# Pooling layer of a diffusion backbone: only the border tokens are pooled ahead of the second half's MLP

**Trace summary.** The page is one execution under the profiler, slowest core; times in us unless marked ns, Lnnn a source line. Parts: engine busy times, 40 slices in busy tenths (PEclk is TensorE's granted clock), DMA queues, the critical chain, the costliest instruction groups (busy, mean ns, idle before and its releaser), DMA issues.

```text
span 2838.7 us, 28216 instructions; the slowest of 8 cores (2821.9 to 2838.7 us)
## 1 busy us (share of the span) xinstructions
PE 2245.2 (79%) x9919; PEld 992.3 (35%) x10120; DVE 1674.4 (59%) x2043; ACT 1301.7 (46%) x1182; POOL 81.6 (3%) x152
## 2 busy tenths in 40 slices
PE   0555539999999999999999914999989944457995
PEld 0222214444444444444444401444434411122442
DVE  5699977634622665663476576634666658744124
ACT  1688856350322432661153234640356548865302
POOL 0000000000000000000000000000010000000000
PEclk9877769999999999999999956999999967778997
DMA  9520175656653232275564300456574311022441
GB/s 274 191 37 1 22 200 148 141 149 155 166 117 74 45 60 45 60 174 130 149 163 97 75 15 15 119 135 151 153 152 71 69 36 30 6 54 47 79 81 63
DMA packets 60778, 280.26 MB, mean 99 GB/s; under 512 B 13792, under 2 KB 13920, under 8 KB 39904
## 3 DMA queue, kind: packets, MB, share of 16 engines
q0 software_dynamic: 28480, 147.37, 28.6%
q1 hardware_dynamic: 32160, 131.09, 13.5%
HBM read 413.14 MB, written 12.65 MB: 150 GB/s over the span
## 4 chain that ended last, share of the span: by engine, by line
PE 63%; ACT 11%; DVE 10%; issue 10%; DMA 4%; SPq 2%; DVEq 0%; ACTq 0%; another core or an unknown queue 0%; POOLq 0%
PE ps L502 62%; DMA arena<-wmodT 2%; DVE arena L1171 2%; ACT arena L770 2%; DMA arena<-xT 1%; PE ps L514 1%; SPq L1716 1%; DVE arena L1294 1%; DVE arena L1177 1%; ACT arena L932 1%; DVE arena L1138 1%; ACT arena L782 1%; ACT arena L946 1%; ACT arena L949 1%; ACT arena L906 1%
## 5 line engine op out<-in xcount | busy, mean ns | idle before, releaser
L502 PE MATMUL ps<-arena 128*128 128x512 bf16 x9563 | 2181.8, 387 | 464.6 <-ACT arena L906 221.2
L502 PEld LDWEIGHTS ps<-arena 128*128 128x128 bf16 x9760 | 963.3, 99 | 1672.6 <-issue 573.7
L738 ACT ACTIVATE arena<-arena 128x1024 bf16<-128x1024 f32 x112 | 117.3, 1047 | 556.8 <-DVE arena L1138 556.8
L811 ACT ACTIVATE arena<-ps,arena 128x1024 bf16<-128x1024 f32 x224 | 247.9, 1109 | 268.1 <-PE ps L502 253.0
L1056 DVE SCALAR_TENSOR_TENSOR arena<-arena 128x1024 f32<-128x1024 f32 x192 | 232.7, 1221 | 226.1 <-DMA arena<-wmodT 225.9
L1138 DVE SCALAR_TENSOR_TENSOR arena<-ps,arena 128x1024 f32<-128x1024 f32 x112 | 143.4, 1283 | 359.0 <-PE ps L502 354.6
L1209 DVE TENSOR_TENSOR arena<-arena 128x1024 bf16<-128x1024 bf16 x224 | 153.8, 691 | 279.5 <-ACT arena L811 278.9
L737 ACT ACTIVATE arena<-arena 128x1024 bf16<-128x1024 f32 x64 | 67.4, 1054 | 210.6 <-DVE arena L1138 210.6
L1294 DVE SCALAR_TENSOR_TENSOR arena<-arena 128x1024 f32<-128x1024 f32 (+1 forms) x96 | 157.4, 1640 | 10.3
L770 ACT ACTIVATE arena<-arena 128x1024 bf16<-128x1024 f32 x88 | 104.8, 1232 | 90.7 <-DVE arena L1177 90.7
L1709 POOL DMA_DIRECT2D arena<-wstream x136 | 72.1, 530 | 2550.4 <-PE ps L502 2441.5
(11 more groups left out here) (144 smaller groups left out, 1081.4 us busy)
## 6 DMA issues: line engine op xcount, KB each, us to landing
arena<-wstream POOLq DMA_DIRECT2D x136, 1024.0 KB, 9.3
arena<-wmodT SPq DMA_DIRECT2D x148, 512.0 KB, 5.2
arena<-wmodT SPq DMA_DIRECT2D x11, 2048.0 KB, 19.9
arena<-xT SPq DMA_DIRECT2D x8, 1024.0 KB, 26.8
xsp<-arena SPq DMA_DIRECT2D x8, 1024.0 KB, 27.6
arena<-xsp SPq DMA_DIRECT2D x8, 1024.0 KB, 12.1
yT<-arena SPq DMA_DIRECT2D x8, 512.0 KB, 3.3
arena<-wgates POOLq DMA_DIRECT2D x2, 1024.0 KB, 12.5
```

The costliest lines, as they stand in the source:

```text
L502: ins = e.matmul(PS[p][:, b], lhsT=ws[i], rhs=xs[i][:, b], start=(i == 0), stop=(i == n - 1))
L738: e.activation(out=zs_of(ln, h, mo), in_=xa, func=AF.Square).then_inc(*zsq.up((ln, h, mo)))
L811: e.activation(out=HID[j], in_=PS[bank['up', l, h, j]], func=AF.Relu, bias=V('b1', l * 32 + j)).then_inc(*relu.up((l, h, j)))
```

**Old kernel.**

- median of three runs: 2851.61 us
- the profiled execution: 2840.24 us
- its span on the slowest core: 2838.7 us
- PE busy: 2245.2 us (79%)
- DVE busy: 1674.4 us (59%)
- ACT busy: 1301.7 us (46%)

**Task.**

```python
def pool_mixer(x, w, scale):
    ...
    for g, win in enumerate(POOL_WINDOWS):
        lo = jnp.clip(t - win // 2, 0, T)
        hi = jnp.clip(t + win - win // 2, 0, T)
        ...
        s = jnp.take(Sg, hi, axis=1) - jnp.take(Sg, lo, axis=1)
        cnt = (hi - lo).astype(jnp.float32)
        pooled.append(s / cnt[None, :, None])
    d = (jnp.concatenate(pooled, axis=-1) - xf).astype(x.dtype)
    y = jnp.einsum('btgc,gcd->btgd', d.reshape(bsz, T, N_POOL_GROUPS, POOL_GROUP), w)
    return y.reshape(bsz, T, D_MODEL) * scale
...
for i in range(DEPTH):
    mod = jax.nn.silu(cond) @ p['w_mod'][i] + p['b_mod'][i]
    sh1, sc1, g1, sh2, sc2, g2 = jnp.split(mod[:, None, :], 6, axis=-1)
    h = x * (1 + sc1) + sh1
    ...
    x = layer_norm(ALPHA * x + g1 * out, p['ln_g'][i, 0], p['ln_b'][i, 0])
    h = x * (1 + sc2) + sh2
    f = squared_relu_mlp(h, p['mlp_w1'][i], p['mlp_b1'][i], p['mlp_w2'][i], p['mlp_b2'][i])
    x = layer_norm(ALPHA * x + g2 * f, p['ln_g'][i, 1], p['ln_b'][i, 1])
```

**Change tried.** Only the 16 tokens next to the middle and the eight before it are modulated into a small tile of 24 columns for each chunk, and eight columns of half 1 are pooled from it, for all chunks at once. Out products and norm of half 1 follow at once. The pooling of half 0 moves beside the first 16 up units of half 1, its out products beside the first four down units, and its norm beside the last down units. The sums of squares for that norm are now added up on VectorE, with one matmul pair at the end. Buffers move: the pooling tiles go into the hidden tiles 20 and up, so relu 20 waits for the pooling's end. The modulation loads of layer 3 get another schedule over the up units, and the pool weights keep their ring slot until the fourth down unit.

```diff
-    NFA = 4 * PW + 24
-    HPA = [f32(REST + i * NFA * 4, NFA) for i in range(2)]
+    POOL_LO = HID_LO + 20 * 2048
+    HPA = [f32(POOL_LO + i * 16 * PW, 4 * PW) for i in range(2)]
...
     _w1 = [k for k in range(1, 26) if k % 3]
+    _w3 = [4, 7, 10, 13] + list(range(15, 28))
...
     def summed(ln, h):
-        return ln % 2 == 1 and (ln, h) != (3, 0)
+        return ln % 2 == 1 and (ln, h) != (3, 0) or (ln, h) == (4, 0)
...
# TensorE, out_proj
-            for h in HALVES[l]:
+            for h in (1,) if l == 2 else HALVES[l]:
...
# TensorE, mlp: in the loop over the down units
+                    if (l, h) == (2, 1):
+                        if mo < 4:
+                            pool_out(g0, 2 * mo)
+                            pool_out(g0, 2 * mo + 1)
+                        if mo == 3:
+                            give(g0, ('out', 2, 0, 7))
+                        if mo == 4:
+                            sum_stats(4, 0)
...
# ScalarE, up
+                if (l, h, j) == (2, 1, 20):
+                    e.wait_ge(*yrec.at((2, 7, 0)))
                 e.activation(out=HID[j], in_=PS[bank['up', l, h, j]], func=AF.Relu,
                              bias=V('b1', l * 32 + j)).then_inc(*relu.up((l, h, j)))
+                if (l, h) == (2, 1) and j < 16 and j % 2 == 0:
+                    pool_first(j // 2)
...
# ScalarE, down
+                if (ln, h) == (5, 1):
+                    if mo < 4:
+                        squares(4, 0, 2 * mo)
+                        squares(4, 0, 2 * mo + 1)
+                    if mo == 3:
+                        sums_out(4, 0)
+                    steps(side, (0, 0, 0, 0, 2, 2, 6, 0)[mo])
...
# ScalarE
+        def pool_first(c):
+            e.wait_ge(*pooled.at('zero'))
+            e.wait_ge(*hx.at((3, 0, c)))
+            if c >= 2:
+                e.wait_ge(*yrec.at((2, c - 2, 0)))
+            e.activation(out=segs(HPA[c % 2], PW)[:, :, 8:264], in_=segs(X[c][:, 0:HT], 256), func=AF.Identity,
+                         bias=modcol(2, 0, c), scale=der(2, 'op1', c)).then_inc(*hpool.up(c))
...
# VectorE, up
+                if (l, h) == (2, 1) and j < 16 and j % 2 == 1:
+                    pool_first(j // 2)
...
# VectorE, mlp: beside the down units
+                if l == 2:
+                    mods_in(3, ('w2', 1, mo), 0)
+                    if mo < 4:
+                        z_sum(4, 0, 2 * mo)
+                        z_sum(4, 0, 2 * mo + 1)
+                    steps(norms[1], (0, 0, 0, 0, 5, 8, 4, 1)[mo])
+                mods_in(l + 1, ('w2', 1, mo), 1 if l == 2 else None)
...
# VectorE; its pool_first(c) holds the pooling of chunk c of the first half as before, without the eight columns of half 1
+        def pool_border():
+            step = Steps('border')
+            he, n = segs(HE, 24), 8 * 24
...
+            for gr, w in enumerate(POOL_WINDOWS):
...
+                e.scalar_tensor_tensor(out=HALL[:, c2, HT:HT + 8], in0=segs(cur, 24)[:, c2, 8:16], scalar=1.0 / w,
+                                       in1=he[:, c2, 8:16], op0=ALU.mult, op1=ALU.subtract).then_inc(*yrec.up((2, 2 * gr, 1)))
```

More of the change, by code:

```diff
@@ L256, in y_of @@
             return b16(HID_LO + kc * 2048, HT)
-        if l == 2 and h == 1:
-            return H[kc][:, half(1)]
+        if l == 2:
+            return H[kc][:, half(h)]
         return b16(HID_LO + kc * 4096 + h * 2048, HT)
@@ L304, in zb_of @@
             return b16(HID_LO + (2 * (mo % 4) + k) * 4096 + 2048, HT)
+        if (ln, h) == (4, 0):
+            return H[mo if k else 1][:, half(0)]
+        if (ln, h) == (5, 1) and not k:
+            return H[3][:, half(1)]
         return H[2 * (mo % 4) + k][:, half(h)]
@@ L344, in build @@
     HPB, PAB, PBB = (f32(EXT_LO + i * 2 * PW * 4, 2 * PW) for i in range(3))
-    NFA = 4 * PW + 24
-    HPA = [f32(REST + i * NFA * 4, NFA) for i in range(2)]
-    PAA, PBA = f32(REST + 2 * NFA * 4, NFA), f32(REST + 3 * NFA * 4, NFA)
+    POOL_LO = HID_LO + 20 * 2048
+    HPA = [f32(POOL_LO + i * 16 * PW, 4 * PW) for i in range(2)]
+    PAA, PBA = f32(POOL_LO + 32 * PW, 4 * PW), f32(POOL_LO + 48 * PW, 4 * PW)
+    HE, PAE, PBE = (f32(POOL_LO + 64 * PW + i * 768, 8 * 24) for i in range(3))
+    HALL, XALL = b16(H_LO, C * T).rearrange("p (c t) -> p c t", t=T), f32(H_LO, C * HT).rearrange("p (c t) -> p c t", t=HT)
     HALVES = [(1, 0)] * 3 + [(0,)]
@@ L354, in build @@
     _w1 = [k for k in range(1, 26) if k % 3]
+    _w3 = [4, 7, 10, 13] + list(range(15, 28))
     for _l in range(1, DEPTH):
         _n = 0
-        for _ph, _slots in ((('w1', 1), range(8, 25) if _l == 1 else _w1), (('w2', 1), [k // 2 for k in range(14)]),
+        for _ph, _slots in ((('w1', 1), range(8, 25) if _l == 1 else _w1 if _l == 2 else _w3), (('w2', 1), [k // 2 for k in range(14)]),
                             (('w1', 0), _w1)):
@@ L414, in summed, with like_sums @@
     def summed(ln, h):
-        return ln % 2 == 1 and (ln, h) != (3, 0)
+        return ln % 2 == 1 and (ln, h) != (3, 0) or (ln, h) == (4, 0)
     def sums_of(ln, h):
-        return (f32(XB[6], HT), f32(XB[7], HT)) if (ln, h) == (5, 0) else (MEAN, RSTD)
+        if (ln, h) == (5, 0):
+            return f32(XB[6], HT), f32(XB[7], HT)
+        if (ln, h) == (5, 1):
+            return XALL[:, 2:6:2, 512:1024], XALL[:, 0:7:6, 512:1024]
+        return MEAN, RSTD
+    def like_sums(ln, h, ap):
+        return segs(ap, 512) if (ln, h) == (5, 1) else ap
     norm_order = [(ln, h) for ln in range(2 * DEPTH) for h in HALVES[ln // 2]]
@@ L549, in out_proj @@
                 g = take('pool')
-                R = RING[slot[g]]
                 gs = [g]
@@ L554, in out_proj @@
                 gs = [take('k8', name), take('k8', name)]
-            for h in HALVES[l]:
+            for h in (1,) if l == 2 else HALVES[l]:
                 for mo in range(C):
                     if kinds[l] == 2:
-                        gr, mi = mo // 2, mo % 2
-                        ks = (gr * 2, gr * 2 + 1)
-                        ws = [R[:, k * 256 + mi * P:k * 256 + (mi + 1) * P] for k in ks]
+                        ks, ws = pool_weights(gs[0], mo)
                     else:
@@ L570, in out_proj, with pool_weights, pool_out, mlp @@
                         give(gs[mo // 4], ('out', l, h, mo))
-            if len(gs) == 1:
-                give(gs[0], ('out', l, 0, 7))
-            if l == DEPTH - 1:
+            if l >= 2:
                 flush()
-        def mlp(l):
+            return gs[0]
+        def pool_weights(g, mo):
+            gr, mi = mo // 2, mo % 2
+            ks = (gr * 2, gr * 2 + 1)
+            return ks, [RING[slot[g]][:, k * 256 + mi * P:k * 256 + (mi + 1) * P] for k in ks]
+        def pool_out(g, mo):
+            ks, ws = pool_weights(g, mo)
+            unit(('out', 2, 0, mo), ws, [y_of(2, k, 0) for k in ks], (z, (4, 0, mo)), [yrec.at((2, k, 0)) for k in ks])
+        def mlp(l, g0):
             for h in HALVES[l]:
@@ L722, in tensor @@
                 lru_both(2, take('bd'))
-            out_proj(l)
-            mlp(l)
+            mlp(l, out_proj(l))
     def scalar(e):
@@ L730, in squares @@
             e.wait_ge(*z.at((ln, h, mo)))
+            if (ln, h) == (4, 0):
+                e.wait_ge(*mm.at(('out', 2, 0, mo | 1)))
             if summed(ln, h):
@@ L743, in sums_out @@
             e.wait_ge(*acc.at((ln, h, 7, 's')))
-            e.activation(out=zb_of(ln, h, 0), in_=S, func=AF.Copy)
+            e.activation(out=like_sums(ln, h, zb_of(ln, h, 0)), in_=S, func=AF.Copy)
             e.wait_ge(*acc.at((ln, h, 7, 'q')))
-            e.activation(out=zs_of(ln, h, 0), in_=Q, func=AF.Copy).then_inc(*zsq.up((ln, h, 'sum')))
+            e.activation(out=like_sums(ln, h, zs_of(ln, h, 0)), in_=Q, func=AF.Copy).then_inc(*zsq.up((ln, h, 'sum')))
         def norm(ln, h):
@@ L801, in out_proj @@
                 norms.append(norm(ln, h))
+            if l == 2:
+                steps(norms[0], 10)
+                norms.append(None)
             return norms
@@ L848, in down @@
                 squares(ln, h, mo)
-                if side is not None:
+                if (ln, h) == (5, 1):
+                    if mo < 4:
[4 more added lines that the diff above has]
+                    steps(side, (0, 0, 0, 0, 2, 2, 6, 0)[mo])
+                elif side is not None:
                     steps(side, 2)
@@ L872, in mlp @@
             run_out(norms[0])
-            run_out(norms[1])
-            down(2 * l + 1, 1)
+            if l == 2:
+                norms[1] = norm(4, 0)
+                down(5, 1, norms[1])
+            else:
+                run_out(norms[1])
+                down(2 * l + 1, 1)
             lnB = norm(2 * l + 1, 1)
-            up(l, 0, None, lnB)
+            up(l, 0, norms[1], lnB)
             down(2 * l + 1, 0, lnB)
@@ L984, in sconv, with pool_border @@
             run_out(side)
-        def pool(l, side):
+        def pool_border(side):
+            he = segs(HE, 24)
+            e.wait_ge(*mm.at(('down', 1, 0, 7)))
```

(111 more changed lines are left out.)

**Predicted.** VectorE was taken to bound the kernel where the change acts. Gain 73 us, less 8 for matmuls, 4 for low clock and 14 for waits, leaves 47: from about 2845 to 2798 us, range 2775 to 2832.

**Effect.** Faster: a run takes 1.2% less time than it did.

The changed kernel takes 0.9882 of the time of the kernel before, with a 95% interval of 0.9848 to 0.9916: about 34 us less of some 2845 us. It took 2805.88 and 2804.27 us; runs in which one die ran at a lower clock than the other are left out on both sides. The profiled execution took 2805.88 us, with a span of 2804.3 us on its slowest core.

A forecast was written before the change was run, and what follows sets the result against it.

The forecast's parts named there:

- The gain: Ahead of the second half's up units: first unit near 1715 us, ending near 1718 instead of 1792, about 73 us less.
- The low clock at the start: At the first up units of the second half: they may start at the low clock, charged at 4 us.
- The return on the way: From the up units to layer 2's last norm sums: 8 us for matmuls and 14 us for waits come back.
- The moved matmuls: Between down units: the first half's eight out products, 32 matmuls of about 0.22 us, 8 us with the sums' matmuls.
- the 14 us for waits: At the down units: 14 us charged for waiting for squares and for the late norm of the first half.
- VectorE falls some 20 us behind: Beside 16 up units: pooling, squarings and modulation products put VectorE some 20 us behind; 13 modulation products are bunched after.
- The 53.4 us: VectorE's waits for modulation loads in the kernel before, 13 in all, cited for the bunched modulation products.
- the three residual sums in each down unit: On VectorE beside the down units: the engine that falls behind carries three residual sums per unit; no separate size.
- The way to the other side: Pool weights hold one of three slots until the fourth down unit; eleven groups wait 7 us each: no gain, 2855 us.

**Why the prediction was right, and where its terms were off.**

The prediction was 2798 us with a range of 2775 to 2832, within 2% as the likeliest case; the runs took 2804 to 2806 us, 1.2% less than the kernel before. The main cause of the measured outcome is that the first half's pooling no longer stands ahead of the up units, which start 71.5 us earlier, and that 32.9 us of this, nearly half, are given back by the end of layer 2. Unless said otherwise, the numbers here are means over the eight cores of a profiled execution, and "the way" is the stretch from the start of the up units to the sums of layer 2's last norm.

- The gain, forecast at 73 us for the earlier start of the up units: the traces show 154.0 - 82.5 = 71.5 us. With the pooling alone put back, the up units started 59.6 us later. So the pooling is 59.6 of the 71.5 us; the other 12 came with the rest of the change, above all the first half's out products, squares and norm, which also left the place ahead of the up units.
- The low clock at the start, forecast at 4 us: the first up unit did run at a granted clock of 0.50, from 1716 to 1722 us on one core, and took 8.4 us where a unit at 1.00 takes 3.5. But it waited for ScalarE, which handed it a normalized chunk every 1.14 us, while the two matmuls on a chunk take 0.85 us at 0.50; so ScalarE and not the clock set its length. All this lies ahead of the run of up units and is in the 71.5 us already, against which stand 73 - 4 = 69 us of the forecast.
- The return on the way, forecast at 22 us (8 for moved matmuls, 14 for waits): the traces show 32.9 us, so that 38.6 us remain at the end of layer 2. The moved matmuls are 36 of about 0.215 us, 8 us as forecast. The term that was mis-sized is the 14 us for waits. TensorE's waits have grown by 18 us: 7.1 for late squares, 6.0 for the accumulator with the mean, 1.2 for the normalized first half and a residual sum, 2.4 at the next half's start and 1.4 for weights. And the low clock that follows the breaks had no charge there: on the way TensorE was busy at a granted clock of 0.50 for 13.9 us, against 4.0 in the kernel before, which at half speed makes about 5 us. On one core 21 matmuls took 8.0 us at a granted clock of 0.55, and 46 took 12.0 us at 0.82, 6 us more than the same number at 0.215 us each. Some 2 us of the return stay unexplained.
- That VectorE falls some 20 us behind and then meets bunched modulation loads was right: it was seven up units behind (24 us), and waited 30.6 us for loads, where the kernel before waited 5.7 beside the same units. (The 53.4 us on which the forecast leaned lay mostly beside the down units and the next half, and the 16 up units that it set against VectorE's work are 55 us, not 57.) It takes both, the pooling and the loads. With the pooling put back ahead and the loads still bunched, the waits for squares were zero and the return was 22.1 us instead of 32.9. With the loads left out and the pooling kept beside the units, the waits were zero too, and 10.6 us came back.
- So two thirds of the return do not come from the pooling beside the up units. With the pooling put back ahead, what is left of the change gains 11.9 us at the start, returns 22.1 and makes the kernel a little slower: 1.0048 of the kernel before (1.0029 to 1.0068). Of these 22.1 us, 8 are the moved matmuls and 10 are waits, 5.7 of them for the accumulator with the mean. The forecast had this part only as a share of its 14 us.
- The forecast blamed the three residual sums in each down unit, as VectorE work. The wait of 6.0 us for the accumulator is a chain: a modulation load that comes late, a product, a residual sum, and three ScalarE passes. With the loads of the up and down units left out it kept 3.7 us. With the unit sent to another accumulator it vanished, but only 2.4 us came of it, no more than the scatter of the cores, since the next up unit then waited for the normalized first half.
- The way to the other side, that pool weights in one of three weight slots would make eleven groups wait 7 us each, did not come about. TensorE waited for weights once, 7.7 us, at a place where it had waited 6.4 before.

The mean span of the cores fell by 39.9 us (2830.7 to 2790.8), as the 38.6 us let expect; that of the slowest core, which sets the time, fell by 34.4 us (2838.7 to 2804.3).

**What to carry to other kernels.**

Moving work off the path in front of a stage pays by its whole length only as long as the engine that takes it stays ahead of the units beside it: here 71.5 us were freed, and 32.9 came back through late squares, a held accumulator, moved matmuls and the clock. Price each part of a move by itself: the pooling's move paid, while the rest of the change returned more (22.1 us) than the 11.9 us that it gained. When an engine is to catch up later, look at what it will wait for in that time: 22 us of work took 53 because its loads, which had two buffers to run ahead in, came late; no run tried more buffers. Before removing a wait, look for the next one close behind it; taking away the 6 us at the accumulator brought 2.4, which is within the scatter of the cores.

**What was not expected of the hardware.**

Breaks of a few us cost more than their length. Five waits of 9.8 us in all, within 15 us, went with a granted clock of 0.55 over that stretch, and a break of 7.05 us with 0.82 over the 19 us around it; with the modulation loads left out, the same stretch of the first down unit ran at 1.00.
A 512 KB modulation load has a median of 5.5 us from issue to landing beside the up units of the changed kernel, but its time depends on what else is on the way. The two longest waits for one, 9.38 and 8.95 us, both lie behind the issue of a 1 MB weight load, at 1818.52 and 1832.33 us:

```profile
1818.52 0.53 POOL L1798 DMA_DIRECT2D arena<-wstream  x1 [13.29 <-PE ps L517]
1832.33 0.53 POOL L1798 DMA_DIRECT2D arena<-wstream  x1 [13.28 <-PE ps L517]
```

The four modulation loads issued from 1819 to 1835 us, right behind these two, took 10.4 to 11.6 us; the three issued from 1744 to 1772 us, with one weight load near its end at the most, took 3.1 to 3.7 us. The weight loads took longer as well: 8.7 to 8.8 us from 1735 to 1778 us, and 10.7 to 12.6 us from 1790 to 1833 us, where modulation loads run beside them. The Trainium skill, "DMA: Bandwidth & Descriptors", section "Queues, rings and completion order", says that a DMA engine takes turns between its queues packet by packet, which would slow both loads. The trace agrees that both are slower together; no run separated the two loads, so that cause stays open.
